# Grouping the three matmul passes of each half unit by their stationary token tile

## The diff under test

In each half, TensorE now waits for `hi` and `lo` together at the start. For each row block and token block it then issues the three products next to each other: high tokens with high weights, the same high tokens with low weights, low tokens with high weights.

```diff
                     pe.wait_ge(hi_ready, U.value(2, h + 1))
-                    for k in range(2):
-                        for t in range(TT):
-                            kt, ts = k0 + 2 * h + k, slice(P * t, P * (t + 1))
-                            o, w = pair[J % 2][t][:, 0:n], hi[:, H % HS, k, 0:n]
-                            pe.matmul(o, oh[:, kt, ts], w, start=first and k == 0, stop=False)
-                            pe.matmul(o, ol[:, kt, ts], w, start=False, stop=False)
                     pe.wait_ge(lo_ready, U.value(2, h + 1))
                     for k in range(2):
                         for t in range(TT):
                             kt, ts = k0 + 2 * h + k, slice(P * t, P * (t + 1))
-                            ins = pe.matmul(pair[J % 2][t][:, 0:n], oh[:, kt, ts], lo[:, H % LS, k, 0:n],
-                                            start=False, stop=last and k == 1)
+                            o, wh, wl = pair[J % 2][t][:, 0:n], hi[:, H % HS, k, 0:n], lo[:, H % LS, k, 0:n]
+                            pe.matmul(o, oh[:, kt, ts], wh, start=first and k == 0, stop=False)
+                            pe.matmul(o, oh[:, kt, ts], wl, start=False, stop=False)
+                            ins = pe.matmul(o, ol[:, kt, ts], wh, start=False, stop=last and k == 1)
                     ins.then_inc(half_used, 1)
```

## The computation

```python
def retention_layer(x, g_norm, w_in, gn, w_out):
    h = rms_norm(x, g_norm)
    p = h @ w_in
    ...
    return o @ w_out

# second_block, its last layer
    hf = rms_norm_2(x, g_ffn[layer])
    x = x + (jax.nn.silu(hf @ w_gate[layer]) * (hf @ w_up[layer])) @ w_down[layer]
```

## Baseline

| measure | before |
|---|---|
| time, median of 3 runs | 2516.85 us (2515.93 to 2517.64) |
| profiled execution, its own time | 2518.61 us |
| span of that execution | 2515.6 us |
| TensorE clock granted, mean | 0.997 |
| TensorE matmuls, busy | 2496.0 us (99%), 11096 |
| TensorE weight loads, busy | 2063.8 us (82%), 11096 |
| VectorE, ScalarE busy | 1578.4 us (63%), 1215.1 us (48%) |
| matmuls of lines 1903, 1904, 1909 | 3536 of each |
| TensorE idle ended by `hi`, by `lo` | 1.1 us, 0.3 us |

### Profiler output for the unedited kernel

How to read it: one execution, slowest core, us unless ns; L and a number is a source line. 1 busy time by engine, 2 the same in 40 slices (tenths; PEclk the granted TensorE clock), 3 DMA queues, 4 the chain that set the end, 5 groups by cost and what they waited for, 6 DMA issues and landing times.

```text
span 2515.6 us, 29311 instructions
## 1 busy us (share of the span) xinstructions
PE 2496.0 (99%) x11096; PEld 2063.8 (82%) x11096; DVE 1578.4 (63%) x1969; ACT 1215.1 (48%) x1529; POOL 182.9 (7%) x304
## 2 busy tenths in 40 slices
PE   9999999999999999999999999999999999999998
PEld 7888788888888888888888888888888888888886
DVE  7565665665665666665766766686655555555556
ACT  6454444444455453544546546465544444444444
POOL 0010000000010100000001100010100000000000
PEclk9999999999999999999999999999999999999999
DMA  9667666665687877777677854575766666666664
GB/s 328 206 219 220 213 208 203 217 211 195 218 234 240 239 223 230 231 233 212 215 234 235 250 160 150 201 236 182 248 216 204 209 203 206 216 209 208 214 203 133
DMA packets 264732, 541.76 MB, mean 215 GB/s; under 512 B 13360, under 2 KB 23728, under 8 KB 264368
## 3 DMA queue, kind: packets, MB, share of 16 engines
q1 hardware_dynamic: 244320, 477.32, 58.9%
q0 software_dynamic: 20160, 62.93, 9.1%
q10 hardware_dynamic: 144, 0.06, 0.0%
HBM read 506.70 MB, written 33.55 MB: 215 GB/s over the span
## 4 chain that ended last, share of the span: by engine, by line
PE 98%; DVE 1%; DMA 0%; ACT 0%; issue 0%; SPq 0%; ACTq 0%
PE job L1904 32%; PE job L1903 32%; PE job L1909 31%; PE group L1927 1%; DMA raw<-in_ret_w_in 0%; PE att L2181 0%; PE att L1948 0%; PE att L2078 0%; PE att L2093 0%; PE group L2203 0%; PE att L2182 0%; PE att L1961 0%; PE att L1958 0%; PE att L1962 0%; PE group L2262 0%; PE att L1951 0%
## 5 line engine op out<-in xcount | busy, mean ns | idle before, releaser
L1136 DVE TENSOR_TENSOR lo<-raw,hi 128x1024 fp32r<-128x1024 f32 (+1 forms) x884 | 1059.7, 1216 | 665.4 <-ACT hi L651 649.6
L651 ACT ACTIVATE hi<-raw 128x1024 fp32r<-128x1024 f32 (+1 forms) x884 | 926.7, 1055 | 1123.0 <-PE job L1909 1114.1
L1903 PE MATMUL job<-hi,xh 128*128 128x512 f32 (+1 forms) x2272 | 887.7, 391 | 1.2 <-ACT hi L651 1.1
L1904 PE MATMUL job<-hi,xl 128*128 128x512 f32 (+1 forms) x2272 | 882.5, 389 | 0.0
L1909 PE MATMUL job<-lo,xh 128*128 128x512 f32 (+1 forms) x2272 | 605.3, 388 | 0.0
L1903 PEld LDWEIGHTS job<-hi,xh 128*128 128x128 f32 x2272 | 426.7, 188 | 91.2 <-issue 4.5
L1904 PEld LDWEIGHTS job<-hi,xl 128*128 128x128 f32 x2272 | 426.9, 188 | 88.6 <-issue 2.1
L1909 PEld LDWEIGHTS job<-lo,xh 128*128 128x128 f32 x2272 | 425.7, 188 | 87.4
L1903 PE MATMUL job<-hi,ah 128*128 128x512 f32 x832 | 326.0, 392 | 0.0
L1904 PE MATMUL job<-hi,al 128*128 128x512 f32 x832 | 324.3, 390 | 0.0
L1909 PE MATMUL job<-lo,ah 128*128 128x512 f32 x832 | 222.6, 390 | 0.0
(11 more groups left out here) (295 smaller groups left out, 1147.4 us busy)
## 6 DMA issues: line engine op xcount, KB each, us to landing
raw<-in_ret_w_in SPq DMA_DIRECT2D x95, 1024.0 KB, 5.2
raw<-in_pool_w_in SPq DMA_DIRECT2D x64, 1024.0 KB, 6.2
raw<-in_w_gate SPq DMA_DIRECT2D x44, 1024.0 KB, 5.2
raw<-in_w_up SPq DMA_DIRECT2D x44, 1024.0 KB, 5.2
raw<-in_w_down SPq DMA_DIRECT2D x44, 1024.0 KB, 5.0
raw<-in_ret_w_out SPq DMA_DIRECT2D x32, 1024.0 KB, 5.1
raw<-in_pool_w_out SPq DMA_DIRECT2D x32, 1024.0 KB, 5.5
raw<-in_w_in SPq DMA_DIRECT2D x28, 1024.0 KB, 5.7
```

The lines of the kernel that those rows point to most:

```text
L651: act.activation(hi[:, (U.at * 2 + h) % HS, :, 0:n], src, ACT.Copy).then_inc(hi_ready, 1)
L1136: dve.tensor_tensor(lo[:, (U.at * 2 + h) % LS, :, 0:n], src, hi[:, (U.at * 2 + h) % HS, :, 0:n].bitcast(F32), ALU.subtract).then_inc(lo_re ...
L1903: pe.matmul(o, oh[:, kt, ts], w, start=first and k == 0, stop=False)
L1904: pe.matmul(o, ol[:, kt, ts], w, start=False, stop=False)
```

## Timing with the edit

The edit hardly moved the run time (+0.29%).

The changed kernel takes 2524.18 us (median of 6 runs, 2522.21 to 2525.38) beside 2517.04 us of the kernel before (median of 6 runs, 2515.61 to 2517.64): 7.1 us more. The ratio is 1.0029 with a 95% interval of 1.0019 to 1.0039, a small slowdown. The profiled execution took 2522.21 us, the lowest of the six, with a span of 2520.3 us.

The account below looks back on a forecast made before the run. TensorE was taken to bound the kernel from end to end, busy for 99% of the span. The sum was 2516.85 us, plus 0 for the pace, plus about 1.5 for the moved wait: 2518.4 us, range 2513 to 2527.

Parts of the forecast that it names:

- The pace: TensorE's matmuls in each half: still 11096 weight loads and 226.7 ns per matmul after the reordering, so 0 us.
- The way to a faster kernel: Same-tile matmuls on TensorE: 3536 save 13.3 ns each, 47 us, for 2470 us; faster by over 0.2% got 0.13.
- The moved wait: Start of each half: VectorE's low weights needed eight matmuls, 1.81 us, earlier; normally met, about 1.5 us in all.
- the first half: The kernel's first half of twelve matmuls: the earlier wait for the low weights costs +1 us.
- the late places: A few halves where VectorE is late after drains, lying in the newly exposed 1.81 us: 0 to 8 us.

## Looking back

### Why the prediction was right in its range and too low in its size

**The main cause.** The kernel became 7.1 us slower because the wait for the low weights stands eight matmuls (1.81 us) earlier in every half, the group of twelve matmuls on 256 weight rows. With that wait alone moved, and the old order kept, the kernel took 2522.33 us against 2516.18 us, 6.1 us more; with the grouping kept and the wait five matmuls into the half it took 2516.14 us, no slower than before. The 1 us between 6.1 and 7.1 us is within the intervals of the two measurements and has no cause shown.

The forecast was 2518.4 us in a range of 2513 to 2527, with a chance of 0.72 on a change within 0.2% and 0.15 on a slowdown beyond that. The measured 2524.18 us lies in the range, but a slowdown of 0.29% is the outcome that got 0.15.

**The pace: right.** The forecast was that a matmul after another on the same stationary tile would still take 226.7 ns, with a load of its own (the weight load that precedes each matmul). The trace after has 11096 loads for 11096 matmuls, and such a neighbour follows after 226.70 ns. The Trainium skill's page "TensorE: Matmul & The Clock Gate", section "Step-by-step: what each phase is for", says that loads and matmuls are separate so that one can load once and multiply repeatedly. This trace does not show that saving: the program only puts two matmuls next to each other, and a load is recorded for each.

**The way to a faster kernel: fell.** A matmul's 226.7 ns are 544 cycles at 2.4 GHz for 512 columns. The rival was that the 32 cycles beyond 512 are the price of a changed tile, and that 3536 matmuls would save 13.3 ns each, 47 us, for 2470 us. They saved nothing. Whether leaving out the load itself would save those cycles was not tried and stays open. The Trainium skill's page "TensorE: Matmul & The Clock Gate", section "Back-to-back issue gap", gives an isolated gap of 512 columns divided by 2.4 plus 2.5 ns, about 216 ns. The trace shows 226.7 ns, and the measurement decides.

**The moved wait: right mechanism, wrong size.** The term was +1 us for the first half and 0 to 8 us for places where VectorE is late, summed as 1.5 us in all, so that half a microsecond was taken for the late places; the whole measured 7.1 us. The first half started 0.53 us later in the profiled execution, so the late places are what was sized too low. The step that failed is taking a lead of 5.6 us from one steady stretch, and a single recorded wait of 0.3 us, as the picture of all halves. That 0.3 us was moreover idle time of the weight loads; the matmuls waited 0.0 us. The record of a wait says only that the limit was passed; it does not say how near the other halves came to it. Put beside each other in the trace before, the start of each half and the end of its subtraction give what was needed: the median lead is 5.6 us, as read, but in 15 of 884 halves the low weights were finished only after the half had begun, 10.2 us late in sum. Only one of them was more than 1.81 us late (1.90 us), so nearly all of that was hidden. Moving the wait to the start exposed them; some of it overlaps with waits that follow anyway. Against the threshold of five matmuls, 1.13 us, three halves remain (1.37, 1.90 and 1.30 us late), which fits with the grouping with the later wait losing nothing measurable (0.5 us of wait, in one place).

**Profile and medians.** The two profiled spans differ by 4.7 us and the medians by 7.1 us. The profiled execution of before was on the slow side of its kernel (2518.61 us against a median of 2517.04), the one of after was the fastest of its six. Near 1557 us the kernel before ran at the lower of TensorE's two clock levels (mean granted clock 0.79 over the 8 us from 1554), which the changed kernel did not in its profile: the first seven matmuls of a half took 2.64 us from the first start to the last there, and 1.47 us in the changed kernel. The lag of the changed kernel's halves fell there from 6.43 to 4.11 us. About 1.2 us of that is this stretch, and 0.7 us is a wait for another operand that was 1.1 us before and 0.4 us after. So the two profiles show less of a slowdown than the medians.

### What to carry to other kernels

A wait that almost never fires can still hide lateness: before moving a wait ahead, measure for each use when the data came, against the new place of the wait, not against the old one. When matmuls are reordered, put the products whose operands come last at the end; here the products of the early operand first kept the grouping and 1.13 of the 1.81 us of slack, and that was enough. Putting matmuls with the same stationary tile next to each other gained nothing by itself here, where each still had its load and the loads were already hidden.

### What the runs showed of the hardware that was not expected

A wait can cost more than its own length. In the profiled execution of the kernel with the wait alone moved, the slowest of its eleven, TensorE's idle time of 2.77 us at the first feed-forward job was followed by a stretch at the lower of its two clock levels, 1.2 GHz. Its timeline:

```profile
1852.96 1.06 ACT L1077 ACTIVATE ah<-fT 128x1024 fp32r<-128x1024 f32 x1 [8.95 <-DMA fT<-across]
1853.93 3.89 ACT L651 ACTIVATE hi<-raw 128x1024 fp32r<-128x1024 f32 x4
...
1855.20 4.63 DVE L1136 TENSOR_TENSOR lo<-raw,hi 128x1024 fp32r<-128x1024 f32 x4
1856.56 0.47 PE L1904 MATMUL job<-hi,xh 128*128 128x512 f32 x1 [2.77 <-DVE lo L1136]
...
1858.17 0.63 PE L1904 MATMUL job<-hi,xh 128*128 128x512 f32 x1
1858.60 0.63 PE L1905 MATMUL job<-hi,xl 128*128 128x512 f32 x1
1859.02 1.91 PE L1909 MATMUL job<-lo,xh 128*128 128x512 f32 x4
```

and its stretch view around that place:

```profile
1853.00:1863.00 10.00, 7.23 (x25) 5.53 (x24) 6.59 (x6) 7.01 (x8) 0.00 (x0) 0.83 0.43 152
```

The matmuls are 430 ns apart instead of 227, the mean granted clock of these 10 us is 0.83, and the kernel falls a further 1.6 us behind after the wait itself (the lag on the kernel before goes from 6.47 us at that half's start to 8.08 us two halves on). In the changed kernel's profile the same place has no wait; there ScalarE waited 5.48 us for its transfer instead of 8.95. So this gap seems to hang on when a transfer lands in an execution, which two profiles suggest and do not prove. The kernels with the early wait do scatter: 2520.31 to 2525.73 us with the wait alone and 2522.21 to 2525.38 us with the full change, while 19 of 21 executions of the kernel before lie between 2515.76 and 2518.07 us. That the clock always follows such a gap is not shown: in the 8 us from 1554 the changed kernel idled for 2.0 us in all (6.03 us busy) at a granted clock of 1.00, and the kernel before for 1.8 us (6.22 us busy) at 0.79.
